# A two-layer encoder step: rows projected before they are normalised, and transposes inside the block inverse

## The diff under test

`x_high` and `x_low` form high and low parts of gain times row, without the factor. Squares are added on GpSimd (`x_sums`), one matmul for a chunk remains of the statistic, and it moves behind the products. The factor stands in a tile `XR`. VectorE multiplies by it when it copies the first three row blocks, the values and all groups of rows out of PSUM (`normed_out`, `raw_out`), where ScalarE copied before; for queries and keys it goes into the rotary tables, on GpSimd. In the inverse, VectorE transposes 32x32 blocks in SBUF (`turned`): the product with an identity and the left product of the first four levels, with its copy, fall away. Some semaphores are merged.

```diff
 def x_stat(c):
+    e.wait_ge(S("fsq_sum"), 1)
     claim(X_BANK)
-    for h in range(2):
...
-        for b in range(4 * h, 4 * h + 4):
-            ins = e.matmul(bank(X_BANK, 0, CW), mean, R2[:, b, chunk(c)], start=(b == 0), stop=(b == DB - 1))
+    e.matmul(bank(X_BANK, 0, CW), mean, R2[:, 0, chunk(c)], start=True, stop=True).then_inc(S("var_psum"), 1)
...
+def x_sums(c):                          # GpSimd
+    e.wait_ge(S("xsq_ready"), 2)
...
+    pool_settled(e.tensor_tensor(sq[:, 0:4, :], sq[:, 0:4, :], sq[:, 4:8, :], ALU.add))
+    pool_settled(e.tensor_tensor(sq[:, 0:2, :], sq[:, 0:2, :], sq[:, 2:4, :], ALU.add))
+    pool_settled(e.tensor_tensor(sq[:, 0, :], sq[:, 0, :], sq[:, 1, :], ALU.add))
+    give(e, "fsq_sum")
...
+    pool_settled(e.tensor_tensor(COS, COS, XR[:, :], ALU.mult))
+    pool_settled(e.tensor_tensor(SIN, SIN, XR[:, :], ALU.mult))
...
 for l in range(DEPTH):                  # TensorE
+    opening(0, 0)
+    opening(0, 1)
+    if l > 0:
+        f_stat(2)
+    opening(1, 0)
     if l == 0:
...
+        x_stat(0)
+    opening(1, 1)
+    if l > 0:
+        x_stat(0)
+    opening(2, 0)
+    x_stat(1)
+    opening(2, 1)
     x_stat(2)
...
-def x_high(c, *quarters):
+def x_high(params, c, *quarters):
...
-        copy(HH[:, 2 * q:2 * q + 2, chunk(c)], R2[:, 2 * q:2 * q + 2, chunk(c)]).then_inc(S("hh_ready"), 1)
+            ins = e.activation(HH[:, b, chunk(c)], R1[:, b, chunk(c)], ACT.Copy, scale=params[:, at:at + 1])
+        ins.then_inc(S("hh_ready"), 1)
...
+            ins = e.scalar_tensor_tensor(out=HL[:, b, chunk(c)], in0=R1[:, b, chunk(c)], scalar=params[:, at:at + 1],
+                                         in1=HH[:, b, chunk(c)].bitcast(F32), op0=ALU.mult, op1=ALU.subtract)
...
+def normed_out(b, c, name, *parts):     # VectorE
+    e.wait_ge(S(name), 1)
...
+        ins = e.tensor_tensor(out, PS[0:m, b * 512 + a:b * 512 + z], X_RMS[c][0:m, a:z], ALU.mult)
...
+    give(e, f"bank{b}")
...
 def tile(i):                            # VectorE, attention
     normalised(0, P, 256)
+    raw_out(d[0] - 1)
     normalised(1, P, 256)
+    raw_out(d[0])
     rotary(i, i % 2)
     raw_lows(range(d[0] - 1, d[1]))
+    raw_out(d[1])
     masked(0, P, 256, mask)
     masked(1, P, 256, mask)
+    raw_out(d[2])
     raw_lows(range(d[1], d[3]))
...
 def level_right(j, s):                  # TensorE
...
-        if s < LEVELS - 1:
-            take(a)
-            for x, h, g, c, r, p in blocks(tiles):
-                at = a * 512 + g * CHUNK
-                ins = e.matmul(PS[r, at:at + CHUNK], XT[u][r, g, :], T1[u][r, g, :], start=True, stop=True)
-            ins.then_inc(S("chain_for_vector"), 1)
...
-            ins = e.matmul(PS[r, at:at + CHUNK], T1[u][r, g, :], XT[u][r, g, :], start=True, stop=True)
+            left, right = (XT, T1) if s < LEVELS - 1 else (T1, XT)
+            ins = e.matmul(PS[r, at:at + CHUNK], left[u][r, g, :], right[u][r, g, :], start=True, stop=True)
...
+def turned(dst, src, n):                # VectorE
+    return e.transpose(dst[:, 0:n, :], src[:, 0:n, :])
...
 def level(j, s):
     for u, tiles in units(j):
+        n, b = 2 * tiles, right_bank(u)
+        x, m = XX[u] if s < LEVELS - 1 else XT[u], at
+        wait_for("chain_for_vector")
+        settled(e.copy_predicated(x[:, 0:n, :], bits(m).unsqueeze(1).broadcast_to([P, n, CHUNK]),
+                                  bank(b, 0, n * CHUNK).rearrange("p (g t) -> p g t", t=CHUNK)))
+        give(e, f"bank{b}")
+        if s < LEVELS - 1:
+            turned(XT[u], XX[u], n).then_inc(S("turned"), 1)
```

More of the change, by code:

```diff
@@ L36 @@
 LEVELS = 5
+LV_STEP = 64
 A_WIDTH, KV_A, R_WIDTH = 512, 128, 512
@@ L57 @@
 G_AT, MU_AT, SH_AT, RV_AT, RK_AT, SINK_AT, PRM_COLS = 0, 56, 71, 86, 110, 114, 122
-C_ID, C_PERM, C_MEAN, C_BD, C_BDM, C_CEN = (i * P for i in range(6))
-C_M3 = 6 * P
+C_ID, C_MEAN, C_BD, C_BDM, C_CEN = (i * P for i in range(5))
+C_M3 = 5 * P
 C_I64 = C_M3 + 4 * CHUNK
@@ L63 @@
 C_LV = C_TWO + CHUNK
-C_AE = C_LV + LEVELS * 2 * CHUNK
-C_AO = C_AE + 2 * 256
-C_EPS = C_AO + 256
+C_EVEN = C_LV + LEVELS * LV_STEP
+C_ODD = C_EVEN + P
+C_FIRST = C_EVEN + 2 * P
+C_EPS = C_FIRST + 2 * P
 C_COLS = C_EPS + 2
@@ L88, in constants @@
     for n in range(LEVELS):
-        s, at = 2 << n, C_LV + n * 2 * CHUNK
-        c[:, at:at + CHUNK] = (i64 // (2 * s) == j64 // (2 * s)) & (i64 // s < j64 // s)
-        c[:, at + CHUNK:at + 2 * CHUNK] = (i64 // (2 * s) == j64 // (2 * s)) & (i64 // s > j64 // s)
+        s, at = 2 << n, C_LV + n * LV_STEP
+        below = (i64 // s > j64 // s) if n < LEVELS - 1 else (i64 // s < j64 // s)
+        c[:, at:at + CHUNK] = (i64 // (2 * s) == j64 // (2 * s)) & below
     cur = np.where((i < 64) & (j >= 64), NEG, 0.0)
     prev = np.where((i >= 64) & (j < 64), NEG, 0.0)
[L94 to L99, removed]
+    for n, mask in enumerate((cur, prev, cur, NEG)):
+        c[:, C_EVEN + n * P:C_EVEN + (n + 1) * P] = mask
     c[:, C_EPS] = RMS_EPS
@@ L140, in build @@
     SEC = sb("SEC", [P, 8])
+    XR = sb("XR", [P, T])
     PS = ctx.enter_context(nc.psum_tensor("PS", [P, 8 * 512], F32))
@@ L155, in S @@
             name = "product_of_" + name[:-5] + "_tile"
+        elif name == "row_psum":
+            name = "product_of_row"
         elif name.endswith("_psum"):
@@ L378, in build @@
     F_RMS = [SIDE[:, T + 2 + c % 2 * CW:T + 2 + (c % 2 + 1) * CW] for c in range(CH)]
-    X_RMS = [SIDE[:, T + 2 + 2 * CW:T + 2 + 3 * CW], tflat[:, DB * CW:(DB + 1) * CW], SIDE[:, T + 2 + 2 * CW:T + 2 + 3 * CW]]
+    X_RMS = [XR[:, chunk(c)] for c in range(CH)]
     X_BANK, F_BANKS = 6, (5, 7, 7)
@@ L602, in _, with pool_settled @@
         move(PRMS[:, :], io["params"])
+        moved()
+        give(e, "moved_for_act", "moved_for_dve")
         move(CST[:, :], io["consts"])
-        moved(2)
-        give(e, "cst_act", "cst_dve", "cst_pe")
+        moved()
+        give(e, "moved_for_act", "moved_for_pe")
+        def pool_settled(ins):
+            ins.then_inc(S("pool_done"), 1)
+            e.wait_ge(S("pool_done"), 1)
+            e.sem_inc(S("pool_done"), -1)
+        def x_sums(c):
+            e.wait_ge(S("xsq_ready"), 2)
+            e.sem_inc(S("xsq_ready"), -2)
+            sq = R2[:, :, chunk(c)]
+            pool_settled(e.tensor_tensor(sq[:, 0:4, :], sq[:, 0:4, :], sq[:, 4:8, :], ALU.add))
+            pool_settled(e.tensor_tensor(sq[:, 0:2, :], sq[:, 0:2, :], sq[:, 2:4, :], ALU.add))
+            pool_settled(e.tensor_tensor(sq[:, 0, :], sq[:, 0, :], sq[:, 1, :], ALU.add))
+            give(e, "fsq_sum")
+        for c in range(CH):
+            x_sums(c)
         for l in range(DEPTH):
@@ L653, in _ @@
             moved(5)
-            give(e, "cached_ready")
+            give(e, "moved_for_pe")
             for i in range(TILES - 2):
@@ L682, in _ @@
             moved(4)
-            give(e, "mem_stored")
+            give(e, "moved_for_act")
             e.wait_ge(S("rows_over"), 1)
@@ L733, in _ @@
             moved()
-            give(e, "x_back")
+            give(e, "moved_for_dve")
             def mem_in(g, ksrc, vsrc):
@@ L764, in _ @@
                 give(e, "fsq_free", "fsq_sum")
+            if l < DEPTH - 1:
+                for c in range(CH):
+                    x_sums(c)
         barrier(e, "pool")
@@ L882, in raw_group @@
                 claim(b)
-                products(bank(b, 0, CW), lambda k, p: W[p][:, k, :], lambda k, p: (HH, HL)[p][:, k, chunk(c)], DB).then_inc(S("dense_psum"), 1)
+                products(bank(b, 0, CW), lambda k, p: W[p][:, k, :], lambda k, p: (HH, HL)[p][:, k, chunk(c)], DB).then_inc(S("row_psum"), 1)
             def by_key(g, n, parts):
@@ L942, in _ @@
             keys_out(P, 1)
-            e.wait_ge(S("cached_ready"), 1)
-            e.sem_inc(S("cached_ready"), -1)
+            e.wait_ge(S("moved_for_pe"), 1)
+            e.sem_inc(S("moved_for_pe"), -1)
             for v in range(2):
@@ L1001, in first_inverse @@
                     returned(2, 3)
-                a, b = left_bank(u), right_bank(u)
-                e.wait_ge(S("xt0_ready"), 1)
-                e.sem_inc(S("xt0_ready"), -1)
-                take(a)
-                for x, h, g, c, r, p in blocks(tiles):
-                    at = a * 512 + g * CHUNK
-                    ins = e.matmul(PS[r, at:at + CHUNK], XT[u][r, g, :], CST[r, C_I64:C_I64 + CHUNK], start=True, stop=True)
-                ins.then_inc(S("chain_for_scalar"), 1)
+                b = right_bank(u)
                 take(b)
@@ L1019, in level_left @@
                     a = left_bank(u)
-                    returned(a)
                     if s == 0:
+                        e.wait_ge(S("turned"), 1)
+                        e.sem_inc(S("turned"), -1)
+                    else:
                         returned(right_bank(u))
@@ L1032, in level_right @@
                     a, b = left_bank(u), right_bank(u)
-                    if s > 0:
+                    if s == 0:
                         returned(b)
+                    else:
```

(175 more changed lines are left out.)

53 lines of the change are left out of this document (14 added, 39 removed).

## The program it belongs to

```python
def rms_norm(x, g):
    y = x * lax.rsqrt(jnp.mean(x * x, axis=-1, keepdims=True) + RMS_EPS)
    return y * g

def token_mix(h, ...):                  # h = rms_norm(x, g), (1024 + 32 rows) x 1024
    P = h @ w_in                        # columns: attention q | k | v, RWKV r | k | v | loras
    q, ka = rope(P[..., :512]), rope(P[..., 512:640])
    attn = sink_attention(q, ka, va)    # windows of 64-row chunks
    rw = rwkv_mix(P[..., 768:], ...)    # S = S*w + (S @ -kk) b + v k, row after row
    return concatenate([attn, rw]) @ w_out

def layer(x, ...):                      # two layers
    x = x + rms_norm(token_mix(rms_norm(x, g0), ...), g1)
    x = x + rms_norm(cross_attend(rms_norm(x, g2), ...), g3)
    return x + rms_norm(swiglu(rms_norm(x, g4)), g5)
```

## Baseline

| What | Before |
|---|---|
| time, median of 3 | 3935.65 us |
| profiled execution: time, span | 3940.52 us, 3938.7 us |
| busy: TensorE, VectorE, ScalarE, GpSimd | 3531.2, 1772.4, 1300.2, 201.8 us |
| mean granted clock of TensorE | 0.935 |
| GpSimd's three adds of a chunk's squares, mean | 3351, 2402, 1701 ns |

### Profiler output for the unedited kernel

The page is one execution under the profiler, slowest core; times in us unless marked ns, Lnnn a source line. Parts: engine busy times, 40 slices in busy tenths (PEclk is TensorE's granted clock), DMA queues, the critical chain, the costliest instruction groups (busy, mean ns, idle before and its releaser), DMA issues. The chain is left out here.

```text
span 3938.7 us, 84155 instructions
## 1 busy us (share of the span) xinstructions
PE 3531.2 (90%) x32590; PEld 3263.9 (83%) x32590; DVE 1772.4 (45%) x2675; ACT 1300.2 (33%) x2505; POOL 201.8 (5%) x258
## 2 busy tenths in 40 slices
PE   6998799868979999999889988998699799999996
PEld 6988477758969999999778875777588699999995
DVE  3254466434563333433543645563355633333334
ACT  3344444323552111111333444442335511111113
POOL 0121000000000000000201210000100000000002
PEclk9999699969989999999989987998799899999998
DMA  2223201127621111111122222001375211111111
GB/s 88 73 87 106 80 22 32 69 89 252 229 76 39 48 48 43 48 43 43 62 60 70 87 91 73 26 27 69 122 255 203 65 44 43 53 43 48 43 48 55
DMA packets 244032, 305.28 MB, mean 78 GB/s; under 512 B 27768, under 2 KB 197232, under 8 KB 242832
## 3 DMA queue, kind: packets, MB, share of 16 engines
q1 hardware_dynamic: 224656, 229.93, 18.4%
q0 software_dynamic: 19072, 71.14, 5.0%
HBM read 228.91 MB, written 65.63 MB: 75 GB/s over the span
## 5 line engine op out<-in xcount | busy, mean ns | idle before, releaser
L789 PE MATMUL PS<-HH,WH 128*128 128x352 f32 (+2 forms) x3584 | 1188.6, 332 | 67.1 <-PEq L773 67.1
L789 PE MATMUL PS<-HH,WL 128*128 128x352 f32 (+2 forms) x3584 | 1165.0, 325 | 0.0
L789 PE MATMUL PS<-HL,WH 128*128 128x352 f32 (+2 forms) x3584 | 1163.3, 325 | 0.0
L789 PEld LDWEIGHTS PS<-HH,WH 128*128 128x128 f32 x3584 | 685.1, 191 | 83.7 <-issue 79.5
L789 PEld LDWEIGHTS PS<-HH,WL 128*128 128x128 f32 x3584 | 685.1, 191 | 2.5 <-issue 0.6
L789 PEld LDWEIGHTS PS<-HL,WH 128*128 128x128 f32 x3584 | 683.1, 191 | 0.0
L2308 DVE TENSOR_TENSOR WL<-WRAW,WH 128x1024 fp32r<-128x1024 f32 x192 | 235.2, 1225 | 662.0 <-DVEq L2307 661.9
L1520 ACT CAST WH<-WRAW 128x1024 fp32r<-128x1024 f32 x216 | 226.4, 1049 | 654.5 <-ACTq L1529 606.9
L1490 PE MATMUL PS<-GH,WH 128*128 128x352 f32 x1056 | 340.1, 322 | 0.0
L1490 PE MATMUL PS<-GH,WL 128*128 128x352 f32 x1056 | 339.5, 322 | 0.0
L1490 PE MATMUL PS<-GL,WH 128*128 128x352 f32 x1056 | 339.5, 322 | 0.0
(11 more groups left out here) (329 smaller groups left out, 4866.2 us busy)
## 6 DMA issues: line engine op xcount, KB each, us to landing
WRAW<-in_w_gate_up SPq DMA_DIRECT2D x88, 512.0 KB, 3.7
W<-split_dram SPq DMA_DIRECT2D x48, 512.0 KB, 4.6
WRAW<-in_w_down SPq DMA_DIRECT2D x44, 512.0 KB, 3.4
WH<-split_dram SPq DMA_DIRECT2D x40, 512.0 KB, 3.7
WL<-split_dram SPq DMA_DIRECT2D x40, 512.0 KB, 4.6
WRAW<-in_w_in SPq DMA_DIRECT2D x38, 512.0 KB, 3.8
raw_dram<-MIX SPq DMA_DIRECT2D x24, 528.0 KB, 2.7
R<-raw_dram SPq DMA_DIRECT2D x24, 512.0 KB, 3.8
```

The costliest lines, as they stand in the source:

```text
L789: ins = e.matmul(out, lhs(k, wp), rhs(k, xp), start=first, stop=(k == n - 1 and xp == 1))
```

## A guess before measuring

TensorE was taken to bound the kernel nearly everywhere (90% of the span busy). Gains of 50 (inverse), 14 (start) and 12 us (change of layer) summed to 76 us: 3860 us predicted, range 3828 to 3905 us.

## Measured

Change in run time: +0.91%.

The changed kernel takes 3967.84 us (median of 4 runs, 3963.67 to 3970.83) against 3935.63 us in the same comparison: a ratio of 1.0091, with a 95% interval of 1.0074 to 1.0107. It is slower, by about 36 us by the ratio and by 32 us between the medians.

The account below looks back on a forecast made before the run.

Parts of the forecast that it names:

- Attention, "no change": Attention: VectorE takes ScalarE's evacuations at about the same price, put at no change.
- The slower case that was named: Attention: VectorE frees the two row banks late, 2 us at each of 72 groups, about 4000 us; slower 0.05.
- Inverse, "about 50 us to come back": Inverse: somewhat over half of the 99 us of removed products comes back, about 50 us.
- TensorE is full there: Levels of the inverse: TensorE close to full, 33.16 of 34 us, against 23.87 on VectorE and 18.83 on ScalarE.
- VectorE's load hardly changes: Inverse: 32x32 transposes on VectorE, one for each copy of 0.70 us that goes, so its load hardly changes.
- The chain as a limit: Inverse: taking work off TensorE helps until the chain from TensorE through ScalarE and VectorE becomes the limit; no size given.
- The clock, "I expect it to stay": Inverse: the clock was 1.00 and was expected to stay.
- Start, 14 us: Start: projections need no factor and can start about 12 us earlier; 14 us kept as gain.
- The late third weight block: Start and change of layer: the factor still gates the evacuations, so the third weight block starts late; no separate size.
- Change of layer, 12 us: Change of layer: TensorE idles 9.8 us before a projection, and projections no longer need the factor; 12 us kept as gain.

## Afterwards

### Why the prediction was wrong

The forecast was 3860 us, 76 us faster; the measured time was 3967.84 us, 0.91% slower. By the stretches of the two profiled executions, the forecast and the result lie 106 us apart. The inverse is the largest part (50 us of gain forecast, 18.8 us of loss), then attention (no change forecast, 34.0 us of loss) and the change of layer (12 us of gain forecast, 4.9 us of loss); the start and the other stretches came out 13 us better than forecast.

**The main cause.** VectorE took over the copying of the projected rows out of PSUM in the attention stage, and with it the signal that lets ScalarE round the next weight block. That put a chain between masks and softmax: row copy on VectorE, rounding on ScalarE, remainder on VectorE, then normalisation, for which TensorE waits. By the same signal ScalarE, which works in order, stood for up to 7.11 us before the rounding and only then copied transposed probabilities out of PSUM, for which TensorE's longest waits, 4.1 us, were made. Attention grew from 432.1 to 466.1 us in both layers, the largest loss against the kernel before. With ScalarE copying those rows again, and their factor left out, the kernel took as long as the one before (ratio 1.0000, 0.9982 to 1.0017). With VectorE still copying, but the weights freed by the last product that uses them, the ratio fell from 1.0091 to 1.0008 (0.9990 to 1.0025). So it was not the copies' time: they cost as little as had been said, 0.52 us each. That these two kernels are level with the old one and not faster goes with the rest of the change, where the start's gain (18.6 us) and the inverse's loss (about 15 us) nearly cancel.

**Attention, "no change".** This step, that VectorE takes over ScalarE's copies at about the same price and nothing else follows, failed. The forecast compared the price of a copy on two engines and did not ask what else the copy released. The slower case that was named, row banks that VectorE frees late, had the right engine and the wrong resource: TensorE waited only 0.4 us for the products of rows in the first attention stage, but 27.8 us (16.2 before) at transposes that need the probabilities.

**Inverse, "about 50 us to come back".** This step, that somewhat over half of the 99 us of removed products is saved, failed in sign. With only the inverse changed the kernel took 3949.38 us, about 15 us more (ratio 1.0038). It was said that TensorE is full there, and that was true: 33.16 of 34 us. But full did not mean that each product was worth its time. When products of the number and size of the removed left products were put back unread, the time did not move (1.0035): they ran in TensorE's waits, and at the higher clock that came with them the other products took less. The levels run as a chain from TensorE through ScalarE's copy and VectorE's masked copy. The transposes cost time in it: the first unit's transpose stands in VectorE's order ahead of the second unit's masked copy, which starts 1.61 us after the first unit's copy with the transposes and 1.17 us after it without, and leaving out the transposes of the levels gave back about 30 us. Whether this order is the whole of it stays open. "VectorE's load hardly changes" was nearly right (390.7 to 402.2 us in the head pairs of both layers, with 90 transposes for 72 copies, as 18 stand ahead of the first level) and said nothing of the order. The chain as a limit had been named; how soon it would be the limit had not.

**The clock, "I expect it to stay".** This failed too. In the work on the pairs of heads, which holds the inverse, the granted clock fell from 0.90 and 0.89 to 0.83 in both layers with only the inverse changed, and came back to 0.90 and 0.87 with the unread products. What such a loss looks like shows best in the attention stage of the changed kernel. After a wait of 3.19 us the granted clock was 0.50, the lower of the two levels, 1.2 GHz, and eight transposes of TensorE took 1.94 us; before the wait it was 1.00, and eight took 1.06 us. So the removed work was paid back twice, as idle time and as slower matmuls: with the unread products the first layer's head pairs had 57.4 us of idle time and 292.1 us of other work on TensorE, without them 72.8 and 323.7 us.

**Start, 14 us.** The direction was right and the size low: 18.6 us up to the first scores. The first projection started 14.6 us earlier. The late third weight block, which was foreseen, cost 9.0 us where 3.3 us had been waited. (GpSimd's adds fell on VectorE's remainders here too: 16 of them took 22.48 us.)

**Change of layer, 12 us.** This failed: the stretch from the first layer's head pairs to the second attention grew by 4.9 us, and TensorE's waits from 1940 us to that attention from 35.5 to 55.5 us. No run takes it apart; the trace shows two things. ScalarE, in order, waits for the first chunk's statistic (10.74 us) before it squares the other chunks and rounds the third one. And GpSimd's adds collide with VectorE's remainders. From the changed kernel, VectorE, GpSimd and ScalarE in order of time:

```profile
1980.89 4.06 DVE L2325 SCALAR_TENSOR_TENSOR HL<-R,PRMS,HH 128x352 fp32r<-128x352 f32 x8 [0.44 <-DVEq L2322]
...
2002.04 13.22 DVE L2325 SCALAR_TENSOR_TENSOR HL<-R,PRMS,HH 128x352 fp32r<-128x352 f32 x8 [5.47 <-DVEq L2322]
...
2001.12 3.16 POOL L619 TENSOR_TENSOR R<-R 128x1408 f32<-128x1408 f32 x1 [6.03 <-POOLq L617]
...
2007.72 3.56 POOL L619 TENSOR_TENSOR R<-R 128x1408 f32<-128x1408 f32 x1 [0.35 <-POOLq L617]
...
1997.16 0.55 ACT L1563 ACTIVATE XR<-PS,CST 128x352 f32<-128x352 f32 x1 [10.74 <-ACTq L1562]
```

The same eight operations took 4.06 us with GpSimd quiet and 13.22 us while it added squares, and TensorE, which needs those remainders, waited 9.69 and 3.14 us. What share of the miss each of the two has stays open, and so does the longest wait there, 15.41 us ahead of the first projection.

### What to carry to other kernels

When work moves to another engine, list what its end releases, not only what it costs: a copy out of PSUM may also free weights for a third engine, and that signal is best given by the product that used them last. Before taking products off a busy TensorE, look for the chain that would be left; if the chain is about as long as the products, removing them may save nothing, and here it cost the clock as well. Adding unread work of the same size back is a cheap test of what the removal is worth. It does not leave the clock alone (0.83 became 0.90 and 0.87), so idle time and clock have to be read beside the time.

### What the runs showed of the hardware

A few GpSimd adds slowed VectorE more than threefold: 13.22 against 4.06 us for eight operations with two inputs from SBUF. GpSimd's own second and third adds took 1.7 and 1.0 us then; some 15 us earlier, beside VectorE's adds of two such inputs, they took 2.83 and 2.09 us. So here either engine was at some time the one that paid. Even an operation on 128x4 elements took 1.75 us in place of 0.17 us beside a GpSimd multiplication of 1.83 us. The Trainium skill, in "SBUF — State Buffer", section "Who interferes with whom", says that a VectorE instruction with two SBUF inputs contends with a GpSimd instruction that reads SBUF; this trace agrees, with those numbers.

A 32x32 transpose of 128x512 fp32 elements on VectorE took 0.71 us, as much as a masked copy of that size (0.72 us). The Trainium skill, in "VectorE: DVE Perf Modes", section "The three transpose paths", says that VectorE transposes 32x32 blocks independently and not across them; the kernel's use agrees, since it stops transposing before the level that joins 32x32 blocks into 64x64.
